# Odd heads in the upper half of the partitions, and narrow head products in row halves of the array

## The edit

The samples' values, attention weights and keys of odd heads are kept in partitions 64 to 71, those of even heads in 0 to 7. Each of the products with them reads its own half, and products of odd heads go to another bank than those of even heads. The products of GLA heads with the states (`o_s` and the prompt's one) read only the head's own 64 rows instead of all 128. VectorE reads the banks in twice as many, narrower, operations, and the samples' GLA keys are copied to both halves.

```diff
+def sample_rows(n):
+    return slice(64 * (n % 2), 64 * (n % 2) + ST)
+def sample_keys(n):
+    return n // 2 if n < HA else SA + (n - HA) // 2
...
-        v_s = at(RES + 9904, "v_s", [ST, NH, V])
-        k_s = at(RES + 10928, "k_s", [ST, SLOTS, P])
-        att_s = at(RES + 11696, "att_s", [ST, NH, ST])
+        v_s = at(RES + 9904, "v_s", [P, NH // 2, V])
+        k_s = at(RES + 10416, "k_s", [P, NH // 2, P])
+        att_s = at(RES + 10928, "att_s", [P, NH // 2, ST])
...
 if name == "v_turn_s":
-    nc.vector.tensor_copy(v_s[:], ps[0:ST, 6:8, :].rearrange(...)).then_inc(ev_dve, 1)
+    turned_s = ps[0:ST, 6:8, :].rearrange("p b (h v) -> p (b h) v", v=V)
+    own(nc.vector.tensor_copy(v_s[sample_rows(0)], turned_s[:, 0::2]))
+    nc.vector.tensor_copy(v_s[sample_rows(1)], turned_s[:, 1::2]).then_inc(ev_dve, 1)
 elif name == "k_turn_s":
-    own(nc.vector.tensor_copy(k_s[:, 0:4], ps[0:ST, 6, :].rearrange(...)))
-    own(nc.vector.tensor_copy(k_s[:, 4:6], ps[0:ST, 7, 0:2 * P].rearrange(...)))
-    nc.vector.tensor_tensor(att_s[:], ps[0:ST, 7, 2 * V:2 * V + NH * ST].rearrange(...), ...)
+    for n in range(2):
+        own(nc.vector.tensor_copy(k_s[sample_rows(n), 0:SA], ps[0:ST, 7, 2 * V:].rearrange(...)))
+        own(nc.vector.tensor_copy(k_s[sample_rows(n), SA:], ps[0:ST, 6, :].rearrange(...)[:, n::2]))
+    for rows in (sample_rows(0), sample_rows(1)):
+        inst = nc.vector.tensor_tensor(att_s[rows], ps[rows, 7, 0:NH // 2 * ST].rearrange(...), ...)
...
 elif name == "o_s":
-    nc.vector.tensor_copy(o[:, :, BLK:], ps[:, 7, 0:NH * ST].rearrange(...)).then_inc(ev_dve, 1)
+    own(nc.vector.tensor_copy(o[:, 0::2, BLK:], ps[:, 6, 0:NH // 2 * ST].rearrange(...)))
+    nc.vector.tensor_copy(o[:, 1::2, BLK:], ps[:, 7, 0:NH // 2 * ST].rearrange(...)).then_inc(ev_dve, 1)
...
 dve.wait_ge(pe_o, 1)
-nc.vector.tensor_copy(o[:, :, 0:BLK], ps[:, 0:2, :].rearrange(...)).then_inc(o_done, 1)
+own(nc.vector.tensor_copy(o[:, 0::2, 0:BLK], ps[:, 0, :].rearrange(...)))
+nc.vector.tensor_copy(o[:, 1::2, 0:BLK], ps[:, 1, :].rearrange(...)).then_inc(o_done, 1)
...
 if part == 1:
     for h in range(NH):
-        last = mm(ps[:, 7, ST * h:ST * (h + 1)], v_s[:, h, :], att_s[:, h, :],
+        rows = sample_rows(h)
+        last = mm(ps[:, 6 + h % 2, ST * (h // 2):ST * (h // 2 + 1)], v_s[rows, h // 2, :], att_s[rows, h // 2, :],
                   start=False, stop=True, skip_group_check=True)
...
 elif name == "k_turn_s":
     for h in range(NH):
-        mm(ps[0:ST, 7, 2 * V + ST * h:2 * V + ST * (h + 1)], e2[:, head_rows(h)[0], BLK:], qo[:, h, BLK:],
+        mm(ps[sample_rows(h), 7, ST * (h // 2):ST * (h // 2 + 1)], e2[:, head_rows(h)[0], BLK:], qo[:, h, BLK:],
            start=True, stop=True)
...
 elif name == "o_s":
     for h in range(NH):
-        mm(ps[:, 7, ST * h:ST * (h + 1)], st_s[:, head_rows(h)[0], :], qo[:, h, BLK:],
-           start=h == 0, stop=False, skip_group_check=True)
+        s, lo, kw = head_rows(h)
+        mm(ps[:, 6 + h % 2, ST * (h // 2):ST * (h // 2 + 1)], st_s[lo:lo + kw, s, :], qo[lo:lo + kw, h, BLK:],
+           start=h < 2, stop=False, skip_group_check=True)
 elif name == "state_s":
     for h in range(NH):
-        last = mm(ps[lo:lo + kw, 6 + s // 4, V * (s % 4):V * (s % 4 + 1)], k_s[:, s, lo:lo + kw], v_s[:, h, :],
-                  start=True, stop=True)
+        rows, bank = sample_rows(h), 6 + s % 2
+        last = mm(ps[lo:lo + kw, bank, V * (s // 2):V * (s // 2 + 1)],
+                  k_s[rows, sample_keys(h), lo:lo + kw], v_s[rows, h // 2, :], start=True, stop=True)
...
 for h in range(NH):
-    mm(ps[:, h // 4, BLK * (h % 4):BLK * (h % 4 + 1)], v_tok[:, h, :], att[:, h, :],
-       start=h % 4 == 0, stop=False, skip_group_check=True)
+    mm(ps[:, h % 2, BLK * (h // 2):BLK * (h // 2 + 1)], v_tok[:, h, :], att[:, h, :],
+       start=h < 2, stop=False, skip_group_check=True)
...
 for h in range(NH):
-    last = mm(ps[:, h // 4, BLK * (h % 4):BLK * (h % 4 + 1)], st[:, head_rows(h)[0], :], qblk[:, h, :],
+    s, lo, kw = head_rows(h)
+    last = mm(ps[:, h % 2, BLK * (h // 2):BLK * (h // 2 + 1)], st[lo:lo + kw, s, :], qblk[lo:lo + kw, h, :],
               start=False, stop=True, skip_group_check=True)
```

More of the change, by code:

```diff
@@ L1062, in read_piece @@
                 if name == "v_turn_s":
-                    nc.vector.tensor_copy(v_s[:], ps[0:ST, 6:8, :].rearrange("p b (h v) -> p (b h) v", v=V)).then_inc(ev_dve, 1)
+                    turned_s = ps[0:ST, 6:8, :].rearrange("p b (h v) -> p (b h) v", v=V)
+                    own(nc.vector.tensor_copy(v_s[sample_rows(0)], turned_s[:, 0::2]))
+                    nc.vector.tensor_copy(v_s[sample_rows(1)], turned_s[:, 1::2]).then_inc(ev_dve, 1)
                 elif name == "k_turn_s":
[L1065 to L1069, removed]
+                    for n in range(2):
+                        own(nc.vector.tensor_copy(k_s[sample_rows(n), 0:SA],
+                                                  ps[0:ST, 7, 2 * V:].rearrange("p (s v) -> p s v", v=P)))
+                        own(nc.vector.tensor_copy(k_s[sample_rows(n), SA:],
+                                                  ps[0:ST, 6, :].rearrange("p (s v) -> p s v", v=P)[:, n::2]))
+                    for rows in (sample_rows(0), sample_rows(1)):
+                        inst = nc.vector.tensor_tensor(att_s[rows], ps[rows, 7, 0:NH // 2 * ST].rearrange("p (h t) -> p h t", t=ST),
+                                                       con[rows, C_SMASK:C_SMASK + ST].unsqueeze(1).broadcast_to([ST, NH // 2, ST]),
+                                                       ALU.mult)
+                        if rows.start:
+                            inst.then_inc(ev_dve, 1)
+                        else:
+                            own(inst)
                 elif name == "att":
@@ L1084, in read_piece @@
                 elif name == "o_s":
-                    nc.vector.tensor_copy(o[:, :, BLK:],
-                                          ps[:, 7, 0:NH * ST].rearrange("p (h t) -> p h t", t=ST)).then_inc(ev_dve, 1)
+                    own(nc.vector.tensor_copy(o[:, 0::2, BLK:], ps[:, 6, 0:NH // 2 * ST].rearrange("p (h t) -> p h t", t=ST)))
+                    nc.vector.tensor_copy(o[:, 1::2, BLK:],
+                                          ps[:, 7, 0:NH // 2 * ST].rearrange("p (h t) -> p h t", t=ST)).then_inc(ev_dve, 1)
                 elif name == "state_s":
@@ L1090, in read_piece @@
                     settle()
-                    own(nc.vector.tensor_tensor(st_s[:, 0:4], st_s[:, 0:4], ps[:, 6, :].rearrange("p (s v) -> p s v", v=V), ALU.add))
-                    nc.vector.tensor_tensor(st_s[:, 4:6], st_s[:, 4:6], ps[:, 7, 0:2 * V].rearrange("p (s v) -> p s v", v=V),
+                    own(nc.vector.tensor_tensor(st_s[:, 0::2], st_s[:, 0::2],
+                                                ps[:, 6, 0:3 * V].rearrange("p (s v) -> p s v", v=V), ALU.add))
+                    nc.vector.tensor_tensor(st_s[:, 1::2], st_s[:, 1::2], ps[:, 7, 0:3 * V].rearrange("p (s v) -> p s v", v=V),
                                             ALU.add).then_inc(ev_dve, 1)
@@ L1108, in _ @@
             dve.wait_ge(pe_o, 1)
-            nc.vector.tensor_copy(o[:, :, 0:BLK], ps[:, 0:2, :].rearrange("p b (h t) -> p (b h) t", t=BLK)).then_inc(o_done, 1)
+            own(nc.vector.tensor_copy(o[:, 0::2, 0:BLK], ps[:, 0, :].rearrange("p (h t) -> p h t", t=BLK)))
+            nc.vector.tensor_copy(o[:, 1::2, 0:BLK], ps[:, 1, :].rearrange("p (h t) -> p h t", t=BLK)).then_inc(o_done, 1)
             def gated(p):
@@ L1449, in piece @@
                     for h in range(NH):
-                        mm(ps[0:ST, 7, 2 * V + ST * h:2 * V + ST * (h + 1)], e2[:, head_rows(h)[0], BLK:], qo[:, h, BLK:],
+                        mm(ps[sample_rows(h), 7, ST * (h // 2):ST * (h // 2 + 1)], e2[:, head_rows(h)[0], BLK:], qo[:, h, BLK:],
                            start=True, stop=True)
                     for s in range(SLOTS):
-                        last = nc.tensor.transpose(ps[0:ST, 6 + s // 4, P * (s % 4):P * (s % 4 + 1)], kd[:, s, BLK:], ident)
+                        bank, at_ = (7, 2 * V + P * s) if s < SA else (6, P * (s - SA))
+                        last = nc.tensor.transpose(ps[0:ST, bank, at_:at_ + P], kd[:, s, BLK:], ident)
                 elif name == "att":
@@ L1634, in _layout @@
     tok = np.arange(ST)
-    consts[0:ST, C_SMASK:C_SMASK + ST] = tok[:, None] <= tok[None, :]
+    for n in range(2):
+        consts[sample_rows(n), C_SMASK:C_SMASK + ST] = tok[:, None] <= tok[None, :]
     def cols(v):
```

## The computation

```python
def chunk_gated_linear(q, k, v, log_a, s0):
    def step(S, xs):
        qi, ki, vi, bi = xs
        q_in = qi * jnp.exp(bi)
        k_in = ki * jnp.exp(-bi)
        att = jnp.where(mask, jnp.einsum('bhtk,bhsk->bhts', q_in, k_in), 0.0)
        o = jnp.einsum('bhtk,bhkv->bhtv', q_in, S) + jnp.einsum('bhts,bhsv->bhtv', att, vi)
        b_last = bi[:, :, -1:, :]
        S = jnp.exp(b_last[:, :, 0, :])[..., None] * S + jnp.einsum(
            'bhsk,bhsv->bhkv', ki * jnp.exp(b_last - bi), vi)
        return S, o
...
def trunk(x, s_gla, s_hgrn, ...):
    for l in range(DEPTH):
        m, sa, sb = mixer(rmsnorm(x, norm_mix[l]), s_gla[l], s_hgrn[l], ...)
        x = x + m
        x = x + swiglu(rmsnorm(x, norm_ffn[l]), w1[l], w3[l], w2[l])
    return rmsnorm(x, norm_final), jnp.stack(sa_list), jnp.stack(sb_list)
```

## The kernel as it stood

| what | value |
|---|---|
| time, median of 3 runs | 378.47 us (378.44 to 378.59) |
| the profiled execution | 378.93 us |
| its span, slowest core (all cores) | 377.1 us (374.4 to 377.1) |
| TensorE matmul busy | 368.0 us, 98% of the span |
| VectorE, ScalarE, GpSimd busy | 34%, 32%, 10% |
| TensorE share of the chain that ended last | 84% |
| mean granted clock of TensorE, by core | 0.993 to 0.999 of full speed |

### Profiler output for the unedited kernel

One profiled execution on the slowest core, in us unless ns is written; L12 is line 12 of the kernel. 1 busy time (PEld: TensorE's weight loads), 2 busy tenths in 40 slices (PEclk: granted clock), 3 DMA queues, 4 the chain that ended last, 5 costly groups with the idle time before them and its releaser, 6 DMA issues.

```text
span 377.1 us, 6910 instructions; the slowest of 8 cores (374.4 to 377.1 us)
## 1 busy us (share of the span) xinstructions
PE 368.0 (98%) x3040; PEld 348.6 (92%) x3040; DVE 128.7 (34%) x248; ACT 122.5 (32%) x225; POOL 38.2 (10%) x58
## 2 busy tenths in 40 slices
PE   8999999999999999999999999999999999999994
PEld 6899879889999988888888989999999999999994
DVE  0766687695737412124100224011111211111113
ACT  2785899784764021211200126032000000010000
POOL 0000000002108950000000030060000000000010
PEclk9999999999999999999998999999999999999999
DMA  7969626110678705432103499969999898878301
GB/s 205 323 237 282 222 88 194 51 62 0 223 243 257 242 1 143 180 104 69 60 34 113 135 308 334 331 195 330 312 330 279 288 275 290 257 271 263 131 2 59
DMA packets 12430, 72.82 MB, mean 193 GB/s; under 512 B 1520, under 2 KB 1904, under 8 KB 5360
## 3 DMA queue, kind: packets, MB, share of 16 engines
q1 hardware_dynamic: 12096, 71.53, 58.9%
q0 software_dynamic: 160, 0.79, 0.5%
q10 hardware_dynamic: 144, 0.07, 0.1%
HBM read 71.03 MB, written 1.34 MB: 192 GB/s over the span
## 4 chain that ended last, share of the span: by engine, by line
PE 84%; DMA 7%; ACT 3%; DVE 2%; issue 2%; SPq 1%; DVEq 0%
PE ps L1558 22%; PE ps L1220 11%; PE ps L1575 11%; PE ps L1189 9%; PE ps L1190 8%; PE ps L1191 8%; DMA raw<-in_R 7%; PE ps L1530 4%; PE ps L1416 2%; PE ps L1420 1%; PE ps L1238 1%; PE ps L1265 1%; ACT raw L617 1%; DVE kb L1018 1%; ACT bx L688 1%
## 5 line engine op out<-in xcount | busy, mean ns | idle before, releaser
L1558 PE MATMUL ps<-hx,raw 128*128 128x136 f32 x704 | 81.9, 279 | 0.0
L1558 PEld LDWEIGHTS ps<-hx,raw 128*128 128x128 f32 x704 | 81.7, 190 | 0.0
L1189 PE MATMUL ps<-x_hi,res_hi 128*128 128x256 f32 x144 | 41.8, 291 | 0.8 <-DVE x_lo L830 0.5
L1220 PE MATMUL ps<-hl,raw 128*128 128x136 f32 x352 | 42.0, 280 | 0.0
L1220 PEld LDWEIGHTS ps<-hl,raw 128*128 128x128 f32 x352 | 41.2, 190 | 0.2 <-issue 0.2
L1575 PE MATMUL ps<-hid,raw 128*128 128x136 f32 x352 | 40.9, 279 | 0.0
L1575 PEld LDWEIGHTS ps<-hid,raw 128*128 128x128 f32 x352 | 40.8, 190 | 0.0
L1190 PE MATMUL ps<-x_lo,res_hi 128*128 128x256 f32 x144 | 40.7, 283 | 0.0
L1191 PE MATMUL ps<-x_hi,res_lo 128*128 128x256 f32 x144 | 40.7, 283 | 0.0
L1189 PE MATMUL ps<-kt_hi,t_hi 128*128 128x512 f32 x112 | 39.5, 353 | 0.0
L1190 PE MATMUL ps<-kt_lo,t_hi 128*128 128x512 f32 x112 | 38.5, 344 | 0.0
(11 more groups left out here) (251 smaller groups left out, 487.3 us busy)
## 6 DMA issues: line engine op xcount, KB each, us to landing
raw<-in_F SPq DMA_DIRECT2D x22, 1024.0 KB, 8.0
raw<-in_D SPq DMA_DIRECT2D x8, 1024.0 KB, 6.7
raw<-in_R SPq DMA_DIRECT2D x4, 1024.0 KB, 11.4
raw<-in_V SPq DMA_DIRECT2D x4, 1024.0 KB, 6.3
raw<-in_S SPq DMA_DIRECT2D x8, 512.0 KB, 4.6
raw<-in_G SPq DMA_DIRECT2D x4, 1024.0 KB, 7.5
raw<-in_O SPq DMA_DIRECT2D x4, 1024.0 KB, 15.2
raw<-in_T SPq DMA_DIRECT2D x8, 448.0 KB, 5.1
```

The costliest lines, as they stand in the source:

```text
L1189: mm(out, a_hi, b_hi, start=first, stop=False, skip_group_check=shared)
L1220: last = mm(tile_ps(name, t), w[:, k, P * t:P * (t + 1)], acts[:, k, :], start=k == 0, stop=k == KD - 1)
L1558: last = mm(ps[:, bank + 2 * e + t, 0:N], w[:, k, P * t:P * (t + 1)], hx[:, k], start=k == 0, stop=k == KD - 1)
```

## Forecast, written ahead of the run

The prediction took TensorE, busy 98% of the span, as the bound; four product groups summed to −2.1 us, less 0.4 for further tiling changes, −1.7, giving 376.8 us, range 376.0 to 378.8 (faster 0.64, within 0.2% 0.26, slower 0.10).

## On the chip

The edit saved 0.85% of the run time.

| | before | after |
|---|---|---|
| time, median | 378.53 us (378.44 to 378.85) | 375.4 us (375.08 to 375.57) |
| ratio | | 0.9915 (0.9898 to 0.9932) |
| the profiled execution, span of the slowest core | 377.1 us | 373.5 us |
| spans of the other cores | from 374.4 us | from 371.9 us |

First the edited products: the timeline of TensorE after, on its slowest core (start, us, engine, line, operation, tiles, count).

What follows compares the result with a forecast made beforehand.

Steps and rivals of the forecast that it cites:

- samples' value products: Samples' value products on TensorE, 16 passes of 8 keys each: from 1.95 us to about 1.1, −0.85.
- both old-state products: Samples' and prompt's old-state products on TensorE, 1.85 and 1.95 us: only four narrow heads gain, −0.7 us together.
- samples' state product: Samples' state product on TensorE: from 1.74 us to 1.2, −0.55, part of it being already in column halves.
- further changes of tiling: TensorE's tiling changes beyond those priced in the products: 0.4 us taken off the summed gain of 2.1.
- sum of the products: The four edited product groups on TensorE: −2.1 us, less 0.4 for further tiling changes, −1.7 us.
- TensorE sets the time and what it saves comes out at the end: TensorE is busy 98% of the span, without data waits there; edited products' savings shorten the kernel almost one for one.
- Row halves overlap loads and products: Odd heads in partitions 64 up and another bank: two heads in the array at once, against about 0.12 us a pass.
- The strongest way to the other side: Weight loads of both row halves share one path, no pass gets shorter: about 379.1 us; no chance of its own given.
- The old-state products gain 0.35 each, 0.45 by narrow passes less 0.1 for changing the tiling: In each old-state product the four narrow heads gain about 0.45 us less 0.1 for the change, −0.7 together.
- VectorE's split copies lie off the path: VectorE's split copies: only that of o lies near the path, 1.1 us of slack taking the extra 0.2 or so.
- The sum holds only what instructions get shorter by: Edited products on TensorE: what they give back shortens the kernel almost one for one, −1.7 us, without a clock term.

## Afterwards

### Why the time fell by more than was forecast

The main cause: the samples' value products, 16 passes on eight rows, took 1.88 us (start to next start) and now take 0.99. That saves 0.89 us directly, and it removes a fall of TensorE's clock to half behind them, which cost another 1.56 us on the slowest core and which the forecast didn't have. With these products alone put back into one row half, the changed kernel took 377.8 us instead of 375.4, and the clock fell again on four of eight cores. With row halves taken out of the state product and both old-state products instead, it took 376.25 us, against 379.0 for the kernel before as run beside it, and the clock fell on no core.

By start-to-start times on the slowest cores (for the old-state products with the product ahead of them, so that entry into the tiling counts):

| part | forecast, us | measured, us |
|---|---|---|
| samples' value products | −0.85 | −0.89 |
| samples' state product | −0.55 | −0.45 |
| both old-state products | −0.7 | −0.22 (−0.16 and −0.06) |
| further changes of tiling | +0.4 | in the lines above |
| samples' attention products | none | −0.19 |
| **sum of the products** | **−1.7** | **−1.75** |
| clock fall between value and state products | none | −1.56 |

These make −3.31 of the 3.6 us between the two slowest spans; the other 0.29 was there before the first edited product that the table counts. The median time fell by 3.1.

- **TensorE sets the time and what it saves comes out at the end: right.** TensorE's only wait for data from 150 us on is one of 0.3 us near the end, in either kernel.
- **Row halves overlap loads and products: right.** 16 passes in 0.99 us are 0.06 a pass, where loading one set of 128 weight columns and using it took 0.12. The strongest way to the other side, that the loads of the two halves stay one after another, is out. Alternating banks without row halves brought nothing: 1.95 us again. The state product came to 0.45 shorter instead of 0.55; there, both GLA heads of a slot go to the same bank, and only slots alternate. The Trainium skill says that different tiles can execute their weight loads and products in parallel (TensorEngine Tiling (Array Packing), Key Properties); the trace agrees, by the 0.99 us for 1.88.
- **The old-state products gain 0.35 each, 0.45 by narrow passes less 0.1 for changing the tiling: wrong, 0.16 and 0.06.** Only four of eight heads are narrow, and the tiling has to be changed on entry and inside the piece. In the middle of the prompt's product the passes do come in pairs every 0.11 us, half the time of two full ones. But the first pair and the last take 0.20 to 0.21, so the eight narrow passes last 0.65 us and not half of 0.89; the product ahead takes 0.09 longer, and the first full pass behind lasts 0.21 instead of 0.11. That makes some 0.4 us for the change and not 0.1; in the samples' product it is 0.2. The Trainium skill says that changing the tiling mode drains TensorE (TensorEngine Tiling (Array Packing), Key Properties); the longer steps on the way in and out agree.
- **The sum of the products came out by luck.** The old-state products fell 0.48 us short and the state product 0.10. The 0.4 us set aside for further changes of tiling and 0.19 that the forecast did not have covered that: the samples' attention products, a fifth group, now write odd heads to other partitions than even ones and take 0.29 us instead of 0.48.
- **VectorE's split copies lie off the path: right.** Two copies of o instead of one left 1.0 us ahead of the sums, against 1.1.
- **The sum holds only what instructions get shorter by: the step that failed.** The forecast took every product at full clock, so that the kernel would shorten by what the products give back, almost one for one. The fall was a term put at nothing without a reason, though the page of the profile before has the sign: in the row of the granted clock one slice of forty, the 22nd (198 to 207 us), reads 8 and not 9, and the cores differ, with mean clocks of 0.993 to 0.999 and spans of 377.1 to 374.4 us. By stretches of 1 us the clock was 0.50 from 202 to 205 us on the slowest core, right behind the products that the change halves, and 1.00 on three cores, which took 374.4 to 375.0 us. Against those three (374.7) the changed kernel (373.0 as a median) gains 1.7 us, which is the forecast; against the five that fell (376.7 on average) 3.7. Since the slowest counts, the kernel before pays for the fall: in each of its twelve executions beside the experiments the slowest core took 376.8 to 377.9 us, with a mean clock of 0.993 to 0.995.

The Trainium skill says that TensorE's clock is gated by how busy the engine has been recently, with two states, half and full (TensorE: Matmul & The Clock Gate, Part 1). The rows here agree as to the states, with 0.50 and 1.00; the busy time of the profile does not tell the two apart, as it is the whole of each 1 us stretch ahead of the fall and in it.

What stays open is what precisely brings the fall. An idle TensorE isn't it, by that busy time. With the value products of the kernel before made in two groups of 0.98 us each, 1.26 us apart, the fall came on one core of eight in the profiled execution instead of five, and the time was 378.92 us; so it is neither certain to come with the long piece (three cores of eight were spared) nor certain to go when it is cut. Nor does the unbroken length of a piece with few moving columns alone decide: behind the samples' old-state product of the kernel before, 16 passes on 128 rows with the same eight moving columns, 1.70 us long, the clock stayed at 1.00 on all eight cores. So it did behind the samples' state product on eight rows with 128 moving columns, 1.66 us long, in the kernel with row halves in the value products and not in the state and old-state products.

### What to carry to other kernels

Before pricing a change of small products on TensorE, compare the spans of the cores and look at the granted clock of each in stretches of 1 us behind the piece: a dip on some cores is time that the slowest core pays, and here halving a thin piece gave 1.56 us back on top of 0.89. Row halves paid best where a piece is narrow throughout (eight heads: 1.88 to 0.99 us); where only half of its heads are narrow, entering and leaving the tiling ate half or more of the gain (0.16 and 0.06 us left of 0.4 to 0.45).

### What was not expected of the hardware

The clock fell to half with TensorE never idle, behind 16 passes on eight rows with eight moving columns (1.88 us), in some cores and not in others that ran the same instructions: five of eight before, four of eight with these products put back into one row half, one of eight with them in two groups, none with them at 0.99 us. A product of 512 columns took 0.63 us in the fall and 0.40 ahead of it.
